# Two more convolution taps per channel tile on TensorE, and three changes of order, in a two-layer decoder trunk

## What was changed

It does four things. Channel tiles 0 to 6 of the convolution have two more taps on TensorE each and two fewer on VectorE; the last tile keeps 17. In the second sweep of the output projection, ScalarE and VectorE copy a turned token tile one piece earlier in their lists, ahead of the split of pieces 17 and 18. Behind the projection, VectorE does the first normalisation step of tiles 2 and 3 before the last step of either. At the end of the expert stage, `high(CA + 3)` and `low(CA + 3)` go ahead of the split of the hidden rows, and `low(CA + 7)` ahead of `activate` and `hidden_low` of the last expert.

```diff
--- before.py
+++ after.py
@@ -25,7 +25,7 @@
 TURN_AFTER = MIX_TILES + 6
 MIX_ORDER = [(i + D // P) % MIX_TILES for i in range(MIX_TILES)]
 TAPS = 31
-PE_TAPS = [12, 10] * (D // P // 2 - 1) + [12, 17]
+PE_TAPS = [14, 12] * (D // P // 2 - 1) + [14, 17]
 TAPS_BEFORE = [sum(PE_TAPS[:i]) for i in range(D // P + 1)]
 DIAGS = 14
 E, GROUPS, PER_GROUP, FF = 16, 4, 4, 512
@@ -805,8 +805,8 @@
                     step(0, 2 * i + 2)
                     step(1, 2 * i + 3)
                 s = E - 2
+                high(CA + 3, s)
                 hidden_high(0, s)
-                high(CA + 3, s)
                 high(CA + 4, s)
                 high(CA + 5, s)
                 out_rows(0, s)
@@ -893,8 +893,8 @@
                         wo_high(0, i)
                 for st in range(MIX_TILES, 2 * MIX_TILES):
                     wo_high(layer, st)
-                    if st in (TURN_AFTER + 1, TURN_AFTER + 2):
-                        xT_half(layer, st - TURN_AFTER - 1)
+                    if st in (TURN_AFTER, TURN_AFTER + 1):
+                        xT_half(layer, st - TURN_AFTER)
                 residual_stats(layer, 2)
                 residual_stats(layer, 3)
                 xT_half(layer, 2)
@@ -1144,17 +1144,18 @@
                 wo_low(layer, first + 5)
                 norm_mid(2 * layer, 1)
                 wo_low(layer, TURN_AFTER)
+                xT_half(layer, 0)
                 wo_low(layer, TURN_AFTER + 1)
-                xT_half(layer, 0)
-                wo_low(layer, TURN_AFTER + 2)
                 xT_half(layer, 1)
+                wo_low(layer, first + 8)
                 wo_low(layer, first + 9)
                 add(2)
                 add(3)
                 for t in (2, 3):
                     norm_variance(layer * 6 + t - 2, t)
                     norm_scaled(t, xrow[:, t, :])
-                    norm_last(2 * layer, t)
+                norm_last(2 * layer, 2)
+                norm_last(2 * layer, 3)
                 xT_half(layer, TT - 2)
                 xT_half(layer, TT - 1)
 
@@ -1325,12 +1326,12 @@
                     step(0, 2 * i + 4)
                     step(1, 2 * i + 5)
                 s = E - 2
+                low(CA + 3, s)
                 hidden_low(0, s)
-                for q in range(CA + 3, CA + 7):
+                for q in range(CA + 4, CA + 8):
                     low(q, s)
                 activate(1, E - 1)
                 hidden_low(1, E - 1)
-                low(CA + 7, s)
 
                 most_reg = dve.value_load(most[0:1, 0:1], min_val=0, max_val=S)
                 with dve.If(most_reg > CAP):
```

## The computation

```python
def _conformer_conv(a, g, conv_w, conv_b, norm_g, norm_b):
    h = a * jax.nn.sigmoid(g)
    hp = jnp.pad(h, ((0, 0), (CONV_WIDTH - 1, 0), (0, 0)))
    y = lax.conv_general_dilated(hp, conv_w[:, None, :].astype(h.dtype), window_strides=(1,), padding='VALID',
                                 dimension_numbers=('NWC', 'WIO', 'NWC'), feature_group_count=CONV_CH)
    y = y + conv_b.astype(y.dtype)
    return jax.nn.silu(_layer_norm(y, norm_g, norm_b))

def reference(x, mem, ...):
    for i in range(DEPTH):                       # DEPTH = 2
        h = x @ p['w_in']
        ...                                      # the mixer of the layer
        mem_out = _memory_attention(mq, mem, p['mem_wkv'])
        y = jnp.concatenate([mix, mem_out], axis=-1) @ p['w_o']
        x = _layer_norm(DEEPNORM_ALPHA * x + y, p['ln_g'][0], p['ln_b'][0])
        f = _moe_ffn(x, router_w, router_bias, p['moe_w_in'], p['moe_w_out'])
        x = _layer_norm(DEEPNORM_ALPHA * x + f, p['ln_g'][1], p['ln_b'][1])
    return x
```

## The kernel as it stood

| what | value |
| --- | --- |
| median of 3 runs | 1356.44 us (1352.81 to 1359.31) |
| the profiled execution's own time | 1352.81 us |
| its span | 1351.0 us |
| TensorE (PE) busy | 1263.7 us, 94% |
| VectorE (DVE) busy | 995.8 us, 74% |
| ScalarE (ACT) busy | 771.2 us, 57% |
| GpSimd (POOL) busy | 114.2 us, 8% |
| chain that ended last, by engine | PE 72%; DVE 14%; ACT 6%; DMA 4%; issue 2% |

### Its profile

The page is one execution under the profiler, slowest core; times in us unless marked ns, Lnnn a source line. Parts: engine busy times, 40 slices in busy tenths (PEclk is TensorE's granted clock), DMA queues, the critical chain, the costliest instruction groups (busy, mean ns, idle before and its releaser), DMA issues.

```text
span 1351.0 us, 16509 instructions
## 1 busy us (share of the span) xinstructions
PE 1263.7 (94%) x5873; PEld 984.3 (73%) x5873; DVE 995.8 (74%) x1056; ACT 771.2 (57%) x946; POOL 114.2 (8%) x153
## 2 busy tenths in 40 slices
PE   7999998889889999999998999998988999999996
PEld 6788886567567788888766787765756778888873
DVE  2335445557688888888774999987768898888876
ACT  3134334443457687778644646547344777777773
POOL 0011111100200000000030000000011000000012
PEclk9999999899899999999999999999989999999998
DMA  8411120010789999999971210110067999999965
GB/s 287 151 63 63 63 68 27 0 63 1 263 292 383 357 397 399 410 409 393 362 258 63 94 63 32 49 46 0 1 249 281 361 373 411 410 398 407 399 252 189
DMA packets 99219, 296.77 MB, mean 220 GB/s; under 512 B 6964, under 2 KB 33588, under 8 KB 99158
## 3 DMA queue, kind: packets, MB, share of 16 engines
q1 hardware_dynamic: 87638, 254.01, 50.3%
q0 software_dynamic: 6912, 25.17, 4.9%
q10 hardware_dynamic: 4608, 16.78, 3.1%
HBM read 272.87 MB, written 23.07 MB: 219 GB/s over the span
## 4 chain that ended last, share of the span: by engine, by line
PE 72%; DVE 14%; ACT 6%; DMA 4%; issue 2%; ACTq 1%; POOL 1%; DVEq 0%; SPq 0%; POOLq 0%
PE ps L1617 20%; PE ps L1619 19%; PE ps L1618 19%; DVE wl L1287 3%; ACT wh L774 3%; DVE xl L1287 2%; PE ps L1815 2%; PE ps L1673 2%; DMA arena<-near,near_i 2%; ACT arena L762 2%; PE ps L1696 1%; PE ps L1685 1%; DVE wl L1120 1%; PE ps L1762 1%; DVE arena L1204 1%
## 5 line engine op out<-in xcount | busy, mean ns | idle before, releaser
L1287 DVE TENSOR_TENSOR xl<-ring,xh 128x2048 fp32r<-128x2048 f32 x128 | 292.3, 2285 | 11.4 <-ACT xh L774 11.2
L774 ACT CAST xh<-ring 128x2048 fp32r<-128x2048 f32 x128 | 243.9, 1909 | 28.5 <-PE ps L1619 26.0
L1287 DVE TENSOR_TENSOR wl<-ring,wh 128x2048 fp32r<-128x2048 f32 x64 | 146.6, 2290 | 58.2 <-ACT wh L774 56.8
L1617 PE MATMUL ps<-xh,xgTh 128*128 128x512 f32 x376 | 151.1, 402 | 7.6 <-DVE xl L1287 6.6
L774 ACT CAST wh<-ring 128x2048 fp32r<-128x2048 f32 x64 | 122.3, 1910 | 60.3 <-PE ps L1619 44.0
L1619 PE MATMUL ps<-xl,xgTh 128*128 128x512 f32 x376 | 147.8, 393 | 0.0
L1618 PE MATMUL ps<-xh,xgTl 128*128 128x512 f32 x376 | 147.3, 392 | 0.0
L1617 PE MATMUL ps<-xh,wh 128*128 128x512 f32 x288 | 113.9, 395 | 1.1 <-DVE xl L938 0.9
L1619 PE MATMUL ps<-xl,wh 128*128 128x512 f32 x288 | 112.2, 390 | 0.0
L1618 PE MATMUL ps<-xh,wl 128*128 128x512 f32 x288 | 112.2, 390 | 0.0
L663 ACT CAST wh<-ring 128x1024 fp32r<-128x1024 f32 x44 | 45.7, 1047 | 103.8 <-PE ps L1619 103.8
(11 more groups left out here) (269 smaller groups left out, 2671.4 us busy)
## 6 DMA issues: line engine op xcount, KB each, us to landing
ring<-in_l_moe_w_in SPq DMA_DIRECT2D x128, 1024.0 KB, 7.2
ring<-in_l_moe_w_out SPq DMA_DIRECT2D x64, 1024.0 KB, 7.3
ring<-in_l_w_in SPq DMA_DIRECT2D x22, 1024.0 KB, 6.8
near<-arena ACTq DMA_DIRECT2D x32, 512.0 KB, 6.7
ring<-in_l_w_o SPq DMA_DIRECT2D x10, 1024.0 KB, 4.8
ring<-in_l_mem_wkv SPq DMA_DIRECT2D x4, 1024.0 KB, 10.3
rows<-xrow SPq DMA_DIRECT2D x8, 512.0 KB, 10.9
xrow<-in_x SPq DMA_DIRECT2D x4, 512.0 KB, 5.1
```

Of the source, the lines that this page charges most:

```text
L774: a.copy(wq_h[q % 3], ring[:, slot_of(n), :]).then_inc(wq_a, 1)
L1287: v_.tensor_tensor(wq_l[q % 3], ring[:, slot_of(n), :], wq_h[q % 3].bitcast(F32), ALU.subtract).then_inc(chunks_used, 1)
L1617: t_.matmul(dst, hi, moving_hi, start=first, stop=False)
```

## A guess before measuring

The prediction took TensorE to set the convolution's time and priced delays on its path elsewhere: 9.8 + 9.6 + 4 + 4.4 = 27.8 us, so 1384 us, between 1373 and 1395.

## On the chip

The kernel now needs 2.8% more time.

The changed kernel takes 1394.66 us (median of 4 runs, 1392.12 to 1397.27) where the kernel before took 1355.97 us beside it (4 runs): 1.0285 times as long, 95% interval 1.0252 to 1.0318, or +38.7 us. The forecast was 1384 us, between 1373 and 1395.

A forecast was written before the change was run, and what follows sets the result against it.

The forecast's parts named there:

- sum of 27.8 us: Whole kernel: 9.8 convolution, 9.6 second sweep, 4 normalisation and 4.4 expert stage added up, giving 1384 us.
- Convolution, forecast +9.8 us: Convolution stage: TensorE sets the time; 14 more taps of three matmuls, 42 x 0.234 us, add 9.8 us.
- strongest way to a faster kernel: Convolution: VectorE paces it, 14 taps give back about 8 us, reorderings cost nothing, 1348 us; chance of faster 0.02.
- Second sweep of the projection (the turned tiles copied earlier), forecast +9.6 us: Output projection's second sweep: copies precede splits of pieces 17 and 18, TensorE starts 2.4 us later, twice in two layers.
- End of the expert stage, forecast +4.4 us: End of each expert stage: a 2.29 us VectorE split precedes hidden_low, TensorE waits: +2.2 us, +4.4 for two layers.
- The priced part: End of each expert stage: TensorE's wait for hidden_low grows by 2.2 us, +4.4 us for two layers.
- later place: Other reordered splits at the end of the expert stage: their later place is off the path, priced at nothing.
- Normalisation, forecast +4 us: Behind the projection: tile 2's last normalisation about 2.0 us later, turn and filler matmuls move along, +4 for two layers.
- part of the delay might vanish in the filler: Behind the projection: filler matmuls may hide part of the normalisation's delay; no size given.
- a few microseconds: Whole kernel: new idle stretches may lower the granted clock and add a few microseconds beyond the 27.8 us sum.

## Afterwards

### Why the prediction held its range, and why its sum fell short

The main cause of the measured +38.7 us is work and waits put on TensorE's path in four places, which the single runs price at +9.2 us (two more taps for each of seven channel tiles), +15.1 us (the turned tiles copied ahead of the split of the next piece of w_o), +10.6 us (the reordered splits at the end of the expert stage) and +6.6 us (the order of the normalisation). Their sum is 41.5 us, with 3 to 5 us of uncertainty in each, beside the 38.7 us of all together.

The range held by 0.3 us: it ended at 1395 us, the median is 1394.66 us, and two of the four runs lie above 1395. The sum of 27.8 us was 10.9 us short, so that the time fell just inside the range and not just outside is luck.

**Convolution, forecast +9.8 us: right.** TensorE was busy 171.82 of 173 us, and 42 more matmuls at 0.234 us lengthened the stage by 9.9 us; with the taps alone the kernel took 1367.42 us beside 1358.14 us. VectorE's 14 dropped taps gave nothing back: TensorE waited for it only 1.2 us in the whole stage, before the change and with the taps alone. That was the strongest way to a faster kernel in the forecast, and it is refuted.

**Second sweep of the projection (the turned tiles copied earlier), forecast +9.6 us: the mechanism right, the size too small.** Four waits of about 2.4 us were forecast, and TensorE does wait 2.5 us for each of the pieces 17 and 18 in each layer, since a copy that can only begin after TensorE's turn now stands in front of that split in two in-order lists. The Trainium skill's page "TensorE: Matmul & The Clock Gate", in its section "Architectural detail: the array is 16× 32×32, not 1× 128×128", calls the queues of ScalarE and VectorE strict FIFO, and the trace agrees: at 340.65 ScalarE splits pieces 18 and 19 only behind the copy of 340.17, although it had been idle for 6.46 us.

Most of the missing part is the clock. Right behind the second wait the granted clock is 0.50, which is 1.2 GHz, and a matmul costs 0.43 us instead of 0.234 us. With this reordering alone the two stretches grew by 15.5 us together; with two useless matmuls in each wait the clock stayed at 1.00, and they grew by 11.1 us. So 4.4 us are the clock's, and the waits themselves measured 11.1 us, not 9.6: about 2.5 us each, and the first matmul behind a wait takes 0.47 us and not 0.23 us. By the times alone the two kernels can't be told apart (+15.1 us, 10.6 to 19.7, and +10.3 us, 6.8 to 14.0); the split of the cost rests on the two traces. The same page, in the section "Wait — 56ns, not 53.3ns?", gives 426.7 ns between the starts of matmuls of 512 columns at the lower level, with which the 0.43 us agree, and 215.7 ns at the upper one, which this kernel's 0.234 us exceed a little.

**End of the expert stage, forecast +4.4 us: too small by more than half.** With the two reorderings alone the kernel took 1367.67 us beside 1356.77 us, +10.6 us (7.1 to 14.1). The priced part was right: TensorE's wait for `hidden_low` rose from 0.60 to 2.78 us, one split of 2.29 us later. In the changed kernel's own trace the stretch between the output rows of experts 13 and 14 grew by 2.2 us in each layer, from 12.4 to 14.6 us, which is the forecast +4.4 us, with the granted clock at 1.00 behind the wait. In the trace of the two reorderings alone the clock was 0.55 behind the same wait in layer 0, the matmuls cost 0.43 us in both layers, and the stretch grew by 3.7 us in each. The forecast added no clock to this wait; what decides whether the clock falls behind it, these runs do not show.

It also called the "later place" of the other reordered splits off the path, but `low(CA + 7)` has an earlier place now, ahead of `activate`. ScalarE makes its input only behind the copy of expert 14's output rows, so VectorE does two splits in a row, 4.5 us, ahead of `activate`, and TensorE waits 3.16 us for it where 1.41 us were. What this costs is not settled: alone it measured +1.0 us, between -1.0 and +2.9. The first reordering was not run alone. By the pair's trace 7.4 us of growth lie ahead of expert 14's output rows, where only the first reordering acts; what the rest of its 10.6 us consists of stays open. Of the 9.4 us by which the changed kernel's two stretches from expert 13's output rows on grew, 4.4 us are those two waits. Another 3.9 us lie in layer 0 between expert 14's output rows and layer 1's first tile, 56.0 us instead of 52.1 us, but that stretch took between 52.4 and 55.4 us in four runs that leave the end of the expert stage as it was.

**Normalisation, forecast +4 us: right as far as the runs can tell.** With the order alone the kernel took 1363.61 us beside 1356.77 us, +6.6 us (3.7 to 9.8), and the two stretches in its trace grew by 5.2 us. Of that, 4.2 us are the later start, twice 2.1 where 2.0 were forecast. The rest is mostly the filler behind the turn, 4.08 us instead of 3.41 us in layer 0 and 4.42 us instead of 4.17 us in layer 1, but five runs with the old order had 3.03 to 4.43 us there, so a longer filler is not shown to belong to the change. The forecast had thought that part of the delay might vanish in the filler; none of it did.

**The clock, forecast as "a few microseconds" in the range and not in the sum.** The waits were priced one by one from the durations of what they wait for, and the matmuls behind them at their old price. In the second sweep that left out 4.4 us, which the filler shows to be the clock's. At the end of the expert stage it left out about 3 us in the trace of the two reorderings alone, and nothing behind the wait for `hidden_low` in the changed kernel's.

**The variance matmuls and the turn of the memory tokens** took longer in the changed kernel's trace (9.40 us instead of 7.72 us, and an idle stretch of 2.70 us instead of 0.67 us ahead of it) and would have invited a story. Both also appear in the run that moved one split at the end of the expert stage (9.22 us and 2.45 us), which leaves layer 1's convolution and its variance alone, and in the run with the taps alone (9.22 us and 2.44 us), which leaves the expert stage alone. They belong to the difference between single executions, and are a part of why the two profiled spans are 43.6 us apart and the medians 38.7 us. What TensorE waits for in that idle stretch the profile does not name; the kernel's text has it wait there for the landing of the memory rows.

### What to carry to other kernels

Where TensorE is full, moving work to it costs its full price, however much the other engine is relieved. In an in-order list, look at what each instruction waits for before moving it: one that waits for TensorE's latest result, put ahead of one that only prepares TensorE's next step, turns an overlap into a chain. Price a new idle stretch of TensorE of some 2.5 us as a range, from the stretch alone to the stretch plus one or two microseconds of slower matmuls behind it, and take the prices from more than one execution's trace.

### What the runs showed of the hardware

In layer 1 of the changed kernel the granted clock was 1.00 behind a first wait of 2.54 us and 0.50 (1.2 instead of 2.4 GHz) behind a second of 2.53 us, with 3.9 us of work between them; in layer 0 it was low behind the first wait as well, at 0.58 to 0.70, and at 0.63 with the earlier copies alone. With the same waits cut to 0.82 us by filler it stayed at 1.00.

The response to an idle stretch is not the same each time. Behind the wait of 2.8 us for the split of expert 14's hidden rows the clock stayed at 1.00 in both layers of the changed kernel, and the matmuls cost 0.43 us in both layers of the kernel with only that stage reordered. And the variance matmuls behind an idle stretch of 2.2 us took 7.7 us in four profiled executions and 9.2 to 9.4 us in four others, in an order that no change of the kernel explains.
